# Latent attention: a pair of heads' values projected by tokens, side by side, without transposes

### Which function is being tuned?

```python
def mla_mixer(h, cos, sin, w_a, g_q, w_uq, g_kv, w_ukv, w_o):
    a = h @ w_a
    cq, ckv, kr = jnp.split(a, [Q_LORA, Q_LORA + KV_LORA], axis=-1)        # 384, 256, 64
    q = (rms_norm(cq, g_q) @ w_uq).reshape(B, S, 8, 128 + 64)
    q_nope, q_rope = q[..., :128], apply_rope(q[..., 128:], ...)
    kv = (rms_norm(ckv, g_kv) @ w_ukv).reshape(B, S, 8, 128 + 128)
    k_nope, v = kv[..., :128], kv[..., 128:]
    k_rope = apply_rope(kr, cos, sin)
    s = (q_nope . k_nope + q_rope . k_rope) * 192 ** -0.5, masked by chunks of 64 tokens
    o = softmax(s) @ v                                                     # per head
    return o.reshape(B, S, 1024) @ w_o
```

### What does the change do?

The values of two heads lie side by side in the weights' unit. The operands of their products change places: 128 tokens of the latent are the loaded matrix, and 256 columns of weights (128 of each head) are streamed, so that tokens come out on partitions. Tokens 0 to 255 go to bank 6, tokens 256 to 511 to bank 5. ScalarE copies them from the banks in four pieces of 128 x 256, each multiplied by the token's reciprocal root, which it reads as one number for each partition. The turning on TensorE, and the evictions of values on VectorE, are left out. ScalarE's copies stand ahead of its two copies of the attention's output.

```diff
--- before.py
+++ after.py
@@ -71,11 +71,11 @@
             h0, h1 = 2 * p, 2 * p + 1
             q = lambda h: [("mla_uq", k, [(h * 192, h * 192 + 128)]) for k in range(3)]
             kn = lambda h: [("mla_ukv", k, [(h * 256, h * 256 + 128)]) for k in range(2)]
-            v = lambda h: [("mla_ukv", k, [(h * 256 + 128, h * 256 + 256)]) for k in range(2)]
+            v = [("mla_ukv", k, [(h * 256 + 128, h * 256 + 256)]) for k in range(2) for h in (h0, h1)]
             qr = [("mla_uq", k, [(h * 192 + 128, h * 192 + 192) for h in (h0, h1)]) for k in range(3)]
             yield q(h0) + q(h1)
             yield qr + kn(h0)
-            yield kn(h1) + v(h0) + v(h1)
+            yield kn(h1) + v
         for m in range(KD):
             yield tile("mla_o", m, KD)
         yield from ffn_units("gate0", "up0", "down0")
@@ -251,7 +251,7 @@
     maskA = sb("maskA", [P, T], R2 + 38 * KB)
     qn = [[sb(f"qn{b}{e}", [P, T], HH + 2 * KB * (2 * b + e)) for e in range(2)] for b in range(2)]
     kn = [[sb(f"kn{b}{e}", [P, T], HH + 8 * KB + 2 * KB * (2 * b + e)) for e in range(2)] for b in range(2)]
-    vA = [[sb(f"vA{b}{e}", [P, QT, P], HH + 16 * KB + 2 * KB * (2 * b + e)) for e in range(2)] for b in range(2)]
+    vA = [sb(f"vA{b}", [P, QT, 2 * P], HH + 16 * KB + 4 * KB * b) for b in range(2)]
     qr = [sb(f"qr{b}", [P, T], HH + 24 * KB + 2 * KB * b) for b in range(2)]
     PT = sb("PT", [P, QT, T], Y)
     vtmp = sb("vtmp", [P, T], Y + 8 * KB)
@@ -263,7 +263,6 @@
     vB = [sb(f"vB{g}", [P, QT, T], (R3 + 4 * KB, C + 2 * KB)[g]) for g in range(2)]
     probsB = [sb(f"probsB{j}", [P, 1280], R3 + 12 * KB + 5 * KB * j) for j in range(2)]
     PTB = [sb(f"PTB{h}", [P, 1280], Y + 5 * KB * h) for h in range(2)]
-    vtmpB = sb("vtmpB", [P, T], Y + 10 * KB)
     biasB = [sb(f"biasB{j}", [P, T], Y + 12 * KB + 2 * KB * j) for j in range(2)]
     gsig = sb("gsig", [P, 16, T], R2)
     kd = [[sb(f"kd{br}{g}", [P, T], R3 + 2 * KB * (2 * br + g)) for g in range(2)] for br in range(2)]
@@ -789,8 +788,11 @@
                 e.wait_ge(*spread.at((BEFORE_A[name], p - 1)))
         else:
             e.wait_ge(*evicted.at((BEFORE_A[name], p)))
-        for k in range(n):
-            mm = product(e, u, at + k, bank[5 + j][:, :], cqh[:, c0 + k, :], cql[:, c0 + k, :], k == 0, k == n - 1)
+        if name in ("v0", "v1"):
+            mm = mla_value_products_pe(e, u, bank[5 + j], (0, 1) if name == "v0" else (2, 3))
+        else:
+            for k in range(n):
+                mm = product(e, u, at + k, bank[5 + j][:, :], cqh[:, c0 + k, :], cql[:, c0 + k, :], k == 0, k == n - 1)
         mm.then_inc(*(proj.done((name, p), ("unit", u)) if i == len(UNIT_A[which]) - 1 else proj.done((name, p))))
         return at + n
 
@@ -801,20 +803,26 @@
                 at = mla_output_pe(e, u, at, p, which, i)
         return u, at
 
-    def mla_values_pe(e, p, i):
-        src = (vtmpB, tmp[7])[i]
-        e.wait_ge(*evicted.at((f"v{i}", p)))
-        for t in range(QT):
-            mm = e.transpose(bank[6 - i][:, t * P:(t + 1) * P], src[:, t * P:(t + 1) * P], ident)
-        mm.then_inc(*turned.done((f"v{i}", p)))
+    def mla_value_products_pe(e, u, bk, tokens):
+        wh, wl = slot[u]
+        for t in tokens:
+            o, c = bk[:, (t % 2) * 2 * P:(t % 2 + 1) * 2 * P], slice(t * P, (t + 1) * P)
+            for k in range(2):
+                w = slice((2 + 2 * k) * P, (4 + 2 * k) * P)
+                e.matmul(o, cqh[:, 3 + k, c], wh[:, w], start=k == 0 and t % 2 == 0, stop=False, skip_group_check=True)
+                e.matmul(o, cqh[:, 3 + k, c], wl[:, w], start=False, stop=False, skip_group_check=True)
+                mm = e.matmul(o, cql[:, 3 + k, c], wh[:, w], start=False, stop=k == 1 and t % 2 == 1, skip_group_check=True)
+        return mm
 
     def mla_values_act(e, p):
         if p >= 2:
             e.wait_ge(*mixed.at(("A", p - 2, 1)))
         for i in range(2):
-            e.wait_ge(*turned.at((f"v{i}", p)))
-            e.activation(vA[p % 2][i][:, :, :], bank[6 - i][:, :].rearrange("p (k c) -> p k c", c=P), ACT.Copy)\
-                .then_inc(*spread.done((f"v{i}", p)))
+            e.wait_ge(*proj.at((f"v{i}", p)))
+            for t in (2 * i, 2 * i + 1):
+                done = e.activation(vA[p % 2][:, t, :], bank[6 - i][:, (t % 2) * 2 * P:(t % 2 + 1) * 2 * P], ACT.Copy,
+                                    scale=stat[:, 40 + t:41 + t])
+            done.then_inc(*spread.done((f"v{i}", p)))
 
     def mla_rope_act(e, p):
         e.wait_ge(*evicted.at(("qr", p)))
@@ -822,15 +830,13 @@
         rope_act(e, ("rope", p), tmp[6])
 
     MLA_TO = {"q0": lambda b: qn[b][0], "q1": lambda b: qn[b][1], "qr": lambda b: tmp[6], "k0": lambda b: kn[b][0],
-              "k1": lambda b: kn[b][1], "v0": lambda b: vtmpB, "v1": lambda b: tmp[7]}
+              "k1": lambda b: kn[b][1]}
 
     def mla_evict_dve(e, p, name):
 
         e.wait_ge(*proj.at((name, p)))
         if name == "q0" and p >= 2:
             e.wait_ge(*scored.at((("A", p - 2), 1, 3)))
-        if name in ("v0", "v1") and p:
-            e.wait_ge(*turned.at((name, p - 1)))
         j = [o[3] for unit in UNIT_A for o in unit if o[0] == name][0]
         dve_scale(e, 5 + j, rs[1] if name[0] == "q" else rs[2], MLA_TO[name](p % 2)[:, :], (name, p))
 
@@ -910,7 +916,7 @@
         if p == 0:
             e.wait_ge(*spread.at(("v1", 0)))
         for k in range(QT):
-            mm = e.matmul(bank[MIXED_IN[h]][:, k * P:T], vA[p % 2][h][:, k, :], PTB[h][:, PT_AT[k]:PT_AT[k] + T - k * P],
+            mm = e.matmul(bank[MIXED_IN[h]][:, k * P:T], vA[p % 2][:, k, h * P:(h + 1) * P], PTB[h][:, PT_AT[k]:PT_AT[k] + T - k * P],
                           start=k == 0, stop=k == QT - 1)
         mm.then_inc(*mixed.done(("A", p, h)))
 
@@ -932,8 +938,6 @@
         spread_tokens_pe(e, 1, "kv", 40)
         mla_unit_pe(e, 1, 0, (1,), u, at)
         mla_unit_pe(e, 2, 0)
-        mla_values_pe(e, 0, 0)
-        mla_values_pe(e, 0, 1)
         for p in range(NA):
             more = p + 1 < NA
             mla_scores_pe(e, p)
@@ -957,9 +961,6 @@
             if not more:
                 out_blocks_pe(e, u, 0, (5,))
             mla_times_v_pe(e, p, 1)
-            if more:
-                mla_values_pe(e, p + 1, 0)
-                mla_values_pe(e, p + 1, 1)
         return u
 
     def mla_act(e):
@@ -989,10 +990,10 @@
             mla_spread_act(e, p, 1)
             if more:
                 round_unit(e)
+            if more:
+                mla_values_act(e, p + 1)
             mla_out_act(e, p, 0)
             mla_out_act(e, p, 1)
-            if more:
-                mla_values_act(e, p + 1)
 
     def mla_dve(e):
         e.wait_ge(*made.at(("q", "inv")))
@@ -1008,8 +1009,7 @@
         e.wait_ge(*made.at(("kv", "inv")))
         mla_evict_dve(e, 0, "k0")
         mla_evict_dve(e, 0, "k1")
-        rope_dve(e, ("rope", 0), tmp[6], qr[0], lambda: mla_evict_dve(e, 0, "v0"))
-        mla_evict_dve(e, 0, "v1")
+        rope_dve(e, ("rope", 0), tmp[6], qr[0])
         for p in range(NA):
             more = p + 1 < NA
             mla_mins_dve(e, p)
@@ -1023,8 +1023,6 @@
                 mla_evict_dve(e, p + 1, "k0")
                 mla_evict_dve(e, p + 1, "k1")
                 rope_dve(e, ("rope", p + 1), tmp[6], qr[(p + 1) % 2])
-                mla_evict_dve(e, p + 1, "v0")
-                mla_evict_dve(e, p + 1, "v1")
             mla_out_dve(e, p, 0)
         mla_out_dve(e, NA - 1, 1)
 
```

### What does the profiler show before the change?

One profiled execution on the slowest core, in us unless ns is written; L12 is line 12 of the kernel. 1 busy time (PEld: TensorE's weight loads), 2 busy tenths in 40 slices (PEclk: granted clock), 3 DMA queues, 4 the chain that ended last, 5 costly groups with the idle time before them and its releaser, 6 DMA issues.

```text
span 1910.9 us, 22729 instructions
## 1 busy us (share of the span) xinstructions
PE 1888.9 (99%) x9020; PEld 1531.4 (80%) x9020; DVE 957.1 (50%) x1715; ACT 730.4 (38%) x1214; POOL 738.1 (39%) x313
## 2 busy tenths in 40 slices
PE   9999999999999999999999999999999999999998
PEld 7777888888888777888888888887777888888887
DVE  6662654452026545374444005896766755555203
ACT  6654422222234545432222124436654433333221
POOL 2333244444452222424444443443213444444442
PEclk9999999999999999999999999999999999999999
DMA  4512222322332222322233332322112323332332
GB/s 164 176 60 82 67 91 99 99 94 95 99 122 73 93 89 80 108 65 92 97 99 99 97 102 89 130 92 68 49 37 67 100 88 99 100 98 90 99 99 88
DMA packets 53304, 178.60 MB, mean 93 GB/s; under 512 B 5808, under 2 KB 8000, under 8 KB 52944
## 3 DMA queue, kind: packets, MB, share of 16 engines
q1 hardware_dynamic: 46928, 165.14, 26.4%
q10 hardware_dynamic: 6272, 12.02, 1.9%
HBM read 175.00 MB, written 6.33 MB: 95 GB/s over the span
## 4 chain that ended last, share of the span: by engine, by line
PE 93%; DVE 4%; ACT 1%; issue 1%; DMA 0%; POOL 0%; SPq 0%; DVEq 0%; ACTq 0%
PE bank L414 26%; PE bank L416 26%; PE bank L415 26%; PE bank L1741 2%; PE bank L1726 1%; PE bank L1772 1%; PE bank L2229 1%; PE bank L1704 1%; PE bank L858 1%; PE bank L913 1%; PE bank L1206 1%; PE bank L1207 1%; PE bank L1211 1%; PE bank L1776 1%; PE bank L853 1%
## 5 line engine op out<-in xcount | busy, mean ns | idle before, releaser
L394 POOL TENSOR_TENSOR wlo<-raw,whi 128x1024 fp32r<-128x1024 f32 x284 | 683.0, 2405 | 1126.2 <-ACT whi L389 1126.2
L389 ACT ACTIVATE whi<-raw 128x1024 fp32r<-128x1024 f32 x286 | 302.8, 1059 | 842.3 <-PE bank L416 812.4
L414 PE MATMUL bank<-hh,whi 128*128 128x512 f32 x1344 | 526.8, 392 | 1.6 <-DVE tmp L527 1.2
L416 PE MATMUL bank<-hh,wlo 128*128 128x512 f32 x1344 | 523.2, 389 | 0.0
L415 PE MATMUL bank<-hl,whi 128*128 128x512 f32 x1344 | 523.1, 389 | 0.0
L414 PEld LDWEIGHTS bank<-hh,whi 128*128 128x128 f32 x1344 | 252.3, 188 | 63.7 <-issue 10.2
L416 PEld LDWEIGHTS bank<-hh,wlo 128*128 128x128 f32 x1344 | 252.2, 188 | 52.9
L415 PEld LDWEIGHTS bank<-hl,whi 128*128 128x128 f32 x1344 | 252.3, 188 | 51.8 <-issue 0.5
L527 DVE TENSOR_TENSOR tmp<-bank,rs 128x512 f32<-128x512 f32 x154 | 105.3, 689 | 235.1 <-PE bank L416 223.1
L414 PE MATMUL bank<-fh,whi 128*128 128x512 f32 (+1 forms) x520 | 197.6, 380 | 0.0
L415 PE MATMUL bank<-fl,whi 128*128 128x512 f32 (+1 forms) x520 | 197.2, 379 | 0.0
(11 more groups left out here) (308 smaller groups left out, 2438.7 us busy)
## 6 DMA issues: line engine op xcount, KB each, us to landing
raw<-stream SPq DMA_DIRECT2D x307, 512.0 KB, 3.4
bias_scratch<-rel_scratch ACTq DMA_DIRECT2D x1, 4096.0 KB, 18.6
biasB<-bias_scratch ACTq DMA_DIRECT2D x16, 256.0 KB, 2.8
w<-w_in ACTq DMA_DIRECT2D x2, 1024.0 KB, 5.9
x<-x_in SPq DMA_DIRECT2D x3, 512.0 KB, 9.2
out<-y SPq DMA_DIRECT2D x8, 128.0 KB, 1.8
out<-y ACTq DMA_DIRECT2D x8, 128.0 KB, 1.9
x<-x_in SPq DMA_DIRECT2D x2, 256.0 KB, 5.4
```

Source lines behind the costliest of these rows:

```text
L389: e.activation(slot[u][0][:, :], raw[u % 2][:, :], ACT.Copy).then_inc(*w_hi.done(u))
L394: e.tensor_tensor(slot[u][1][:, :], raw[u % 2][:, :], slot[u][0][:, :].bitcast(F32), ALU.subtract)\
L414: e.matmul(o, wh, h, start=first, stop=False, skip_group_check=skip)
L416: return e.matmul(o, wl, h, start=False, stop=last, skip_group_check=skip)
```

### How fast was the old version?

| | before |
|---|---|
| median of three runs | 1912.99 us (1912.77 to 1914.49) |
| profiled execution | 1913.07 us, span 1910.9 us |
| TensorE matmul busy | 1888.9 us (99%), 9020 matmuls |
| TensorE weight load busy | 1531.4 us (80%), 9020 loads |
| VectorE busy | 957.1 us (50%) |
| ScalarE busy | 730.4 us (38%) |
| GpSimd busy | 738.1 us (39%) |
| granted TensorE clock | 0.999 of full speed |
| chain that ended last | TensorE 93%, VectorE 4%, ScalarE 1%, issue 1% |

### What was expected?

TensorE, busy in 99% of the span and 93% of the chain of waits, was taken as the bound. 4.7 us of turning less 0.4 us of products gave 4.3, kept as 4.2: 1908.8 us, between 1907.6 and 1910.4.

### Did it help?

Run time stayed within half a per cent, down by 0.14%.

The changed kernel takes 1910.80 us (median of 22 runs, 1909.63 to 1911.62); the kernel before took 1913.41 us beside it (22 runs, 1912.77 to 1914.53). The ratio is 0.9986 (95% interval 0.998 to 0.9992): 2.6 us faster, where 4.2 us were forecast, and above the forecast range. The profiled execution of after took 1911.06 us, with a span of 1908.9 us.

The account below looks back on a forecast made before the run.

Parts of the forecast that it names:

- The turning takes 0.97 us at a boundary and 1.78 us ahead of the first pair: TensorE's turning of values, removed at three boundaries (2.9 us) and ahead of the first pair: together 4.7 us saved.
- 24 products of 256 columns cost 0.1 us more than 12 of 512: A pair's values on TensorE: 2.9 us instead of 2.82 us, 0.1 us more for a pair, 0.4 us in all.
- The scaling moves to ScalarE and hides: Four short ScalarE copies for a pair, instead of VectorE's scaling, hide in the 4.3 us of probabilities times values.
- What the change takes from TensorE there should come off the end: Around the boundaries of two pairs, TensorE's instructions stand close together, so its saving should shorten the whole kernel: 4.3 us.
- The strongest way to a slower kernel: Exchanged value products keep 0.23 us each: 2.7 us more for each of four pairs, about 1919 us; slower given 0.04.

### Why the prediction missed

It had the right sign and place: TensorE's turning of values was worth its time, and most of that came off. The outcome is 2.6 us (1910.8 us), where the prediction had 4.2 us (1908.8 us) and a range up to 1910.4 us. Of the 2.0 us between the two times 0.4 us is the starting point: the forecast was counted from 1912.99 us, three runs of the kernel before, and 22 runs beside the changed kernel gave 1913.41 us. Step by step:

- *The turning takes 0.97 us at a boundary and 1.78 us ahead of the first pair.* That is what it took. Leaving it out gives back 0.87 us at a boundary, as a run that left out the turning alone shows: 0.10 us of the scores' own start had been hidden behind it.
- *24 products of 256 columns cost 0.1 us more than 12 of 512.* They cost 0.14 us (2.96 us against 2.82). With the step above, the sum of 4.7 us for the turning less 0.4 us for the products is mis-sized by half a microsecond: the attention gained 3.8 us, not 4.3. That alone would have left the kernel at 1909.6 us, within the range.
- *The scaling moves to ScalarE and hides.* It does. A boundary without the turning gained 0.87 us with the evictions of values still on VectorE; with the evictions gone and the longer products in, the change gains 0.71 to 0.77. At the first pair leaving out VectorE's evictions also takes away a wait of TensorE of 0.47 us.
- *What the change takes from TensorE there should come off the end.* This is the step that failed. The prediction looked for new waits where the change acts and put every loss behind that at nothing, without a reason; 1.07 us were lost some 400 and 1000 us behind it.

The main cause of what is missing is the place of the loads of TensorE's own code, 16 KB in about 27 us. The change adds 16 matmuls with their weight loads to TensorE's program, so later loads of code come earlier against the work. At the ends of both feed-forward parts such a load then fell within the weight load that begins a row of them: it took 4.77 us instead of 3.34 us, a later load of the row reached ScalarE late, and TensorE waited 0.44 and 0.24 us for sums of squares, where it had waited for none. The lead of the changed kernel fell there by 0.61 and 0.46 us. Two runs show that it is this and not the earlier TensorE. With the idle matmuls (on zeros, unused) that TensorE runs ahead of its first product made 4 wide ones instead of 16 and nothing else changed, the code loads moved away, both waits went, and the changed kernel took 1909.3 us instead of 1910.8. By its trace 1.0 us of these 1.5 us came back at the two ends; the rest isn't explained, so that 1909.3 us lies so near the forecast of 1908.8 us is in part luck. And with ten matmuls of the kernel before split in two, the code loads moved in, the same waits came, and that kernel took 1915.4 us instead of 1913.4, with no part of this change in it. A kernel that left out the turning alone kept its whole lead of 3.8 us to the end, with its code loads elsewhere.

Between the two traces the sum closes: 3.80 us gained in the attention, less 0.76 us that the trace of the changed kernel lost ahead of the attention and 1.07 us at the two ends, is 1.97 us, and the last matmul comes 2.00 us earlier. Between the medians it is 2.61 us, near the 2.73 us without the loss of 0.76 us, which fits a loss that not every execution has.

That early loss has a code load in it too. In the trace of the changed kernel it began at 21.43 us, while SyncE, which issues the weight loads, was issuing other loads; one issue took 2.17 us instead of 0.44 us, the weight load behind it went out at 23.86 us instead of 22.02, and GpSimd began the low part of that weight 0.78 us later. In the trace of the kernel before, with the same program up to there, the code load began at 22.72 us, when these issues were done. The kernel with ten matmuls split, also the same up to there, had its code load at 21.15 us, an issue of 2.20 us and a lag of 0.37 us. So this loss is put down to the execution and not to the change; that wasn't tested by itself.

The strongest way to a slower kernel, products of 256 columns at the 0.23 us of 512, did not happen: they follow at 0.12 us, with the latent as the loaded matrix as well.

The Trainium skill, page "Runtime: NRT & Kernel Launch", section "Instruction fetch mechanics", states that an engine's code is refilled in blocks of 16 KiB, 256 instructions, through a DMA queue of its own, and that crossing a block's edge is mostly hidden. The trace of the changed kernel agrees with the block: 71 loads of 1.16 MB in all, where 9036 matmuls and as many weight loads would make 70.6 blocks of 256, an estimate from the page's figure. It agrees for TensorE itself too, as every wait of TensorE that this trace shows was ended by another engine; but the weight load into which the code load falls pays, with 1.4 us.

### What carries over to other kernels?

A change that adds or takes away a few dozen instructions of the engine with the longest program moves all its later code loads against the work. Where a stage runs close behind its weight loads, 20 instructions were worth 2 us here, and 1.07 us of the 3.8 us gained was lost in this way by the change itself. A difference of 0.1% between two variants may tell of that and not of the change: compare the traces far behind the change, instruction by instruction, and see where the lead falls. And an instruction that is removed gives back less than it took by whatever it had hidden of the start behind it.

### What did the runs show of the hardware?

- A code load of 16 KB that falls into a weight load of 512 KB can delay it by 1.0 to 1.7 us: 4.77, 4.55 and 5.06 us instead of 3.34 to 3.52. All six traces together, from 100 us on, have 79 weight loads with no other beside them and a code load that began 0.9 to 2.1 us behind their issue: every one took 4.1 us or more (4.83 in the median), where 1061 such loads without a code load took 3.38 us in the median. With the code load 2.2 to 3.2 us behind the issue, 77 of 154 took over 4 us and 77 took 3.1 to 3.7. So the place of the code load in the kernel before, 2.95 us behind the issue at the first end, wasn't safe by itself.
- A DMA's issue can be held up as well. In the latents of the changed kernel SyncE's issue of the gains took 2.17 us instead of 0.44, while a code load was under way for 2.02 us; in the kernel with ten matmuls split the issue ahead of it took 2.20 us instead of 0.42 in the same way. In the four other traces, with their code loads at other times, these issues took 0.42 to 0.44 us.
- A plain float32 matmul is two records, and at the start of the kernel each took 0.2 us whether it had 128 columns (32 records up to 7.58 us) or 64 (64 records in 13.9 us): making these idle matmuls narrower saved nothing, and their number counted.
